# Odd mixers of a two-group decoder trunk: the bias of half of each v tile is added on VectorE instead of TensorE

### Which function is being tuned?

```python
def odd_mixer(h, w_in, b_in, ln_v_g, ln_v_b, w_s, b_s, w_out):
    n, length, _ = h.shape
    z = jax.nn.gelu(h @ w_in + b_in)
    u, v = jnp.split(z, 2, axis=-1)
    v = layernorm(v, ln_v_g, ln_v_b)
    t = min(length, CHUNK)
    ...
    ws = jnp.where(mask, w_s[:, :t, :t], 0).astype(v.dtype)
    vc = v.reshape(n, n_chunks, t, C_HEADS, C_HEAD_DIM)
    s = jnp.einsum('hts,bnshd->bnthd', ws, vc) + b_s[:, :t].T[None, None, :, :, None]
    s = s.reshape(n, length, D_C)
    y = (u * s) @ w_out
    return y, v[:, -t:]
```

### What was edited?

For every tile of v but the last one in a group's order, the bias matmul of the first half is left out, and the first of the eight products starts the accumulation. VectorE waits for the filled bank, adds the bias to it in place from a new tile that holds the bias on all partitions, and ScalarE's GELU waits for that addition. The addition of a tile comes behind the statistics of the tile before and ahead of the ticks. The new tile lies over a buffer of the even layers and is loaded once per odd layer, by one more transfer. The second half of each tile, and the last tile, keep their bias matmuls.

```diff
+def added_by_dve(b, i, g):
+
+    return g == 0 and i < tiles_of(b) - 1
...
+    ln_off = top["at"]
     ln_t = [place("ln%d" % i, (512,), F32) for i in range(2)]
+    vbb = place("vbb", (512,), F32, ln_off)
...
-                    pe.matmul(t[:, :], onesM[:, :], vbr[:, g * 512:(g + 1) * 512], start=True, stop=False)
+                    plain = added_by_dve(b, i, g)
+                    if not plain:
+                        pe.matmul(t[:, :], onesM[:, :], vbr[:, g * 512:(g + 1) * 512], start=True, stop=False)
                     for k in range(KC):
                         mm = pe.matmul(t[:, :], h[:, k, c0:c0 + 128], wt[:, 4 * k:4 * k + 4, :].rearrange(
-                            "p a b -> p (a b)"), start=False, stop=(k == KC - 1))
+                            "p a b -> p (a b)"), start=(plain and k == 0), stop=(k == KC - 1))
...
-                    act.wait_ge(*full("ov", b, l, ti, g))
+                    act.wait_ge(*(at("vb", b, l, ti) if added_by_dve(b, i, g) else full("ov", b, l, ti, g)))
...
+        def rows_biased(b, l, ti):
+            dve.wait_ge(*full("ov", b, l, ti, 0))
+            t = ps.tiles[ps.index("ov", b, l, ti, 0)]
+            dve.tensor_tensor(out=t[:, :], in0=t[:, :], in1=vbb[:, :], op=ALU.add).then_inc(*inc("vb", b, l, ti))
...
             tiles = tile_order(b)
+            if b == 0:
+                dve.wait_ge(*at("vbbload", o_))
+            rows_biased(b, l, tiles[0])
             for i, ti in enumerate(tiles):
...
                 dve.bn_aggr(out=stat[:, ti, 12:14], in_=stat[:, ti, 0:12]).then_inc(*inc("vvar", b, l, ti))
+                if i + 1 < len(tiles) and added_by_dve(b, i + 1, 0):
+                    rows_biased(b, l, tiles[i + 1])
                 tick(row_ticks(b, i))
...
+                sp.dma_start(out=vbb[:, :], in_=vb_d[o_:o_ + 1, 0:512].partition_broadcast(128)).then_inc(
+                    *inc("vbbload", o_, by=16))
```

More of the change, by code:

```diff
@@ L646, in odd @@
             tiles = tile_order(b)
-            for ti in tiles:
+            for i, ti in enumerate(tiles):
                 seg = seg_of(ti)
```

### Where does the old version spend its time?

How to read it: one execution, slowest core, us unless ns; L and a number is a source line. 1 busy time by engine, 2 the same in 40 slices (tenths; PEclk the granted TensorE clock), 3 DMA queues, 4 the chain that set the end, 5 groups by cost and what they waited for, 6 DMA issues and landing times.

```text
span 2944.7 us, 48017 instructions; the slowest of 8 cores (2933.1 to 2944.7 us)
## 1 busy us (share of the span) xinstructions
PE 2841.9 (97%) x16806; PEld 1367.4 (46%) x16806; DVE 1506.3 (51%) x2683; ACT 1011.6 (34%) x1755; POOL 239.4 (8%) x413
## 2 busy tenths in 40 slices
PE   4969999999999999999999999999999999999998
PEld 2434455544445445544444444545444544555443
DVE  2555753362457863353336676335444877334433
ACT  3355440240244550331225445033223445032121
POOL 2201000000010110000010001000000110000000
PEclk8989999999999999999999999999999999999999
DMA  8775466644425366634455456674344344333642
GB/s 176 164 150 120 77 131 126 133 86 74 83 66 95 71 124 128 131 72 74 84 103 100 92 103 119 127 135 79 72 74 85 73 86 72 72 64 81 132 76 86
DMA packets 57602, 294.38 MB, mean 100 GB/s; under 512 B 7572, under 2 KB 20884, under 8 KB 26904
## 3 DMA queue, kind: packets, MB, share of 16 engines
q0 software_dynamic: 38736, 256.89, 47.2%
q1 hardware_dynamic: 18632, 34.42, 4.1%
HBM read 498.34 MB, written 13.24 MB: 174 GB/s over the span
## 4 chain that ended last, share of the span: by engine, by line
PE 86%; DVE 4%; issue 4%; DMA 3%; ACT 2%; SPq 0%; DVEq 0%; ACTq 0%; POOL 0%; POOLq 0%
PE ps L452 77%; PE ps L661 4%; DMA ring<-w_d 3%; PE ps L551 2%; DVE tmp L1126 1%; ACT gat L882 1%; PE ps L497 1%; DVE x L1162 1%; PE ps L435 1%; PE ps L659 1%; SPq L1594 0%; PE ps L680 0%; ACT h L832 0%; PE ps L566 0%; DVE gat L1191 0%
## 5 line engine op out<-in xcount | busy, mean ns | idle before, releaser
L452 PE MATMUL ps<-h,ring 128*128 128x512 bf16 (+1 forms) x7232 | 1387.2, 351 | 21.2 <-DMA ring<-w_d 9.6
L452 PEld LDWEIGHTS ps<-h,ring 128*128 128x128 bf16 x7232 | 647.3, 98 | 723.3 <-issue 62.0
L452 PE MATMUL ps<-fbuf,ring 128*128 128x512 bf16 (+1 forms) x5120 | 948.7, 347 | 0.0
L882 ACT ACTIVATE gat<-ps 128x512 f32<-128x512 f32 (+1 forms) x714 | 375.1, 533 | 1033.9 <-PE ps L452 1005.3
L452 PEld LDWEIGHTS ps<-fbuf,ring 128*128 128x128 bf16 x5120 | 458.4, 98 | 491.0 <-issue 7.2
L1162 DVE SCALAR_TENSOR_TENSOR x<-ps,mods,x 128x512 f32<-128x512 f32 x384 | 287.9, 750 | 675.4 <-PE ps L452 673.4
L1521 DVE TENSOR_TENSOR fbuf<-gat 128x512 bf16<-128x512 f32 (+1 forms) x640 | 392.1, 624 | 442.4 <-ACT gat L882 434.9
L1637 POOL DMA_DIRECT2D ring<-w_d x228 | 123.4, 542 | 2409.2 <-PE ps L452 2236.8
L804 ACT ACTIVATE gat<-x 128x512 f32<-128x512 f32 (+1 forms) x262 | 148.2, 566 | 423.3 <-DVE x L1162 367.3
L452 PE MATMUL ps<-mo,ring 128*128 128x512 bf16 (+1 forms) x1280 | 243.9, 349 | 18.5 <-issue 11.5
L832 ACT ACTIVATE h<-tmp,mods 128x512 bf16<-128x512 f32 x248 | 176.9, 718 | 87.4 <-DVE tmp L1126 85.5
(11 more groups left out here) (116 smaller groups left out, 1144.3 us busy)
## 6 DMA issues: line engine op xcount, KB each, us to landing
ring<-w_d POOLq DMA_DIRECT2D x228, 1024.0 KB, 8.6
y_d<-x SPq DMA_DIRECT2D x6, 1024.0 KB, 4.3
stk<-a4b SPq DMA_DIRECT2D x32, 135.0 KB, 5.3
stk<-a SPq DMA_DIRECT2D x32, 135.0 KB, 6.8
x<-x_d POOLq DMA_DIRECT2D x2, 2048.0 KB, 28.6
x<-x_d SPq DMA_DIRECT2D x2, 2048.0 KB, 20.1
stk<-a4b POOLq DMA_DIRECT2D x16, 135.0 KB, 5.2
stk<-a POOLq DMA_DIRECT2D x16, 135.0 KB, 5.5
```

The lines of the kernel that those rows point to most:

```text
L452: mm = pe.matmul(t[:, 0:n], wt[:, tile * nk + k, :], src[:, k, c0:c0 + n], start=(k == 0), stop=(k == nk - 1))
L882: act.activation(out=t[:, 0:n], in_=bank[:, 0:n], func=func).then_inc(*inc(name, *key))
```

### How long did it take before?

| what | value |
|---|---|
| median of 3 runs | 2946.21 us (2946.12 to 2946.99) |
| profiled execution, its own time | 2946.29 us |
| its span on the slowest core | 2944.7 us (all cores: 2933.1 to 2944.7) |
| granted TensorE clock, by core | 0.990 to 0.995 |
| TensorE (PE) busy | 2841.9 us, 97% |
| VectorE (DVE) busy | 1506.3 us, 51% |
| ScalarE (ACT) busy | 1011.6 us, 34% |
| GpSimd (POOL) busy | 239.4 us, 8% |
| bias matmuls of v (line 659) | 68, of 34 tiles |

### What was expected?

The prediction took VectorE to pin the first group's output projection: +1.5 us there and -0.7 us in the second group, over two layers +1.6 us on 2946.2. It forecast 2947.5 us, range 2941.5 to 2952.

### Did it help?

Run time went up by 0.52%.

The changed kernel took 2964.02 us in the median of 13 runs, against 2947.88 us for the kernel before in the same comparison. The ratio is 1.0052, with a 95% interval of 1.0038 to 1.0066, so about 15 us more (1.0052 x 2946 less 2946; 11 to 19 us by the interval). The medians include some executions in which the cores of one die showed a lower granted clock and took longer, the ratio does not, so sizes are read from the ratio and from the traces. The time lies above the range of the prediction (2941.5 to 2952 us). The profiled execution took 2960.47 us. Here is the head of its page: span, busy time by engine.

What follows compares the result with a forecast made beforehand.

Steps and rivals of the forecast that it cites:

- One bias matmul takes 0.216 us and 30 of them go, 6.5 us of TensorE time: Rows of the two odd layers: TensorE never rests there, so removing 30 bias matmuls saves 6.5 us of pure TensorE time.
- An addition costs VectorE 0.7 us: Rows of the odd mixers: each addition in PSUM takes 0.7 us, about 5.6 us per nine-tile group, 4.9 per eight-tile group.
- In the first group VectorE ties down the output projection, so the gain is lost in waits: First group, gates and output projection: TensorE leaves the rows 1.7 us earlier, but its waits for VectorE take that gain.
- The additions of the first tiles fall into VectorE's idle time, and it ends the rows 1.8 us later, +1.5 us a layer: First group's rows: idle time takes early additions, the last four or so mostly delay VectorE, about 1.8 us; +1.5 us a layer.
- The second group keeps half of its 1.5 us of matmuls a layer: Second group of each odd layer: VectorE is less loaded, so half the matmul saving stays, -0.7 us a layer.
- The forecast's sum: Both odd layers together: 2 x (1.5 - 0.7) = +1.6 us on 2946.2 us, about no change.

### Why was the prediction wrong?

The prediction was 2947.5 us, about no change; measured was 1.0052 times the time before, some 15 us more. The main cause: the additions delay VectorE's sequence through the rows, and the stages behind the rows are timed by VectorE and not by TensorE. They cost 12.8 us on a core that is hit by nothing else: VectorE's instructions of the two odd layers took 413.0 us with the change and 400.2 us with the same matmuls removed and no addition made. Of this 9.7 us fall on the first group, nearly the whole time of its 16 additions (10.8 us), and 3.1 us on the second, a third of its 14 (9.5 us). The removed matmuls give 1.4 us back (401.6 us before), and 11.4 are left. The rest, 2 to 6.5 us, falls on half of the cores, which set the chip's time, and comes from a weight load that GpSimd issues later.

- **One bias matmul takes 0.216 us and 30 of them go, 6.5 us of TensorE time.** The count and the size are right, but little of the 6.5 us was to be had. With no addition in their place the least delayed cores gained 1.4 to 1.6 us and the chip nothing (ratio 1.0014, 0.9998 to 1.0029). With the additions there, keeping the matmuls as well changed 413.0 us to 413.4.
- **An addition costs VectorE 0.7 us.** Right: 0.675 us in the median. The Trainium skill, "VectorE: DVE Perf Modes", section on the TRN2 errata, has 691 ns for an fp32 addition of two tensors of 512 elements; the trace is within 3% of it for the one in PSUM (0.675), and 8% lower for the one from and to buffers in SBUF (0.639 in the median), where the measurement decides.
- **In the first group VectorE ties down the output projection, so the gain is lost in waits.** Right. TensorE's wait ahead of that projection stayed 1.5 to 1.9 us, whatever was removed from or added to its rows.
- **The additions of the first tiles fall into VectorE's idle time, and it ends the rows 1.8 us later, +1.5 us a layer.** This is the step that failed, and most of the miss: the first group took 4.7 us longer in layer 1 and 4.5 in layer 3, forecast 1.5. VectorE had 9.2 us of idle time between its first statistics and its first gate, and with seven additions of 0.675 us more in that stretch it still had 8.6. That idle time was not slack. VectorE waits there for ScalarE's GELU, 6.0 us in the first group of the first odd layer before the change, and ScalarE waits for earlier steps of VectorE: 7.6 us for the steps of the other norm and 6.0 us for the normalised rows that free a row buffer. It is a loop, in which time added on VectorE can lengthen the turn. One such turn, from the variance of one tile to that of the next, took 4.37 us before and 4.97 with the addition, with the same 0.74 us of waiting for the GELU in it. The loop is read from the traces; no run opened it.
- **Who waits for the addition was not priced.** The GELU waits for it, so it lengthens the loop also where VectorE itself would have had time. Additions of nearly the same length (0.639 us) with no one waiting for them cost 7.8 us instead of 12.8. The first addition of a group is the plainest case: the first statistics came 5.40 us behind the first product, and 3.96 us behind it both before and with additions that nobody waits for.
- **The second group keeps half of its 1.5 us of matmuls a layer.** Wrong in sign: it took 0.9 and 1.1 us more. Its end, too, hangs on VectorE: TensorE waits 1.3 us for the squares of the output projection's sums, where it had waited for nothing before. Even without any addition only 0.5 to 0.6 us came off here.
- **What the prediction didn't see.** GpSimd computes the reciprocal roots that VectorE waits for and also issues the weight loads, in one fixed sequence. The second half of the u weights comes behind the last root, so a late VectorE makes a late load. On four cores TensorE waited 1.6 to 3.2 us for it in each odd layer, and after five of these eight waits its clock ran at half for 3.4 us. Moving that one load ahead of the last root brought all cores to 413 us and the chip from 1.0052 to 1.0037 times the time before. The margin had been small: with the matmuls removed and nothing added TensorE came earlier, and on four cores it waited 1.3 to 2.3 us for the same load.

The forecast's sum has a slip of its own, which changes nothing here: it takes 1.5 us a layer where the step before it has 1.8, with no reason given, and comes to 2947.8 us where 2947.5 is forecast.

Why those four cores and not the others is only argued. They enter the odd layer some 6 to 10 us behind the others, and in the first odd layer their load took 10.3 to 11.2 us from issue to landing, where the same load on the cores ahead of them took 8.3 to 8.8: it meets the others' third load, which they issue at about the same moment. No run varied that.

### What carries over to other kernels?

Idle time between an engine's waits absorbs new work only if what it waits for doesn't hang, over other engines, on that engine's own earlier work; the test is to follow the waits around once and see whether they come back. New work for a helper engine is best priced twice, by its duration and by who waits for its result. When an engine is made late, look at everything in its followers' fixed sequences, weight loads above all, since they may be issued behind the work that now waits.

### What did the hardware show that was not expected?

TensorE's clock fell to half for 3.4 us after some short waits between busy stretches, down to 2.0 us, and not after others of the same length. Two waits of the changed kernel, each with the stretch behind it (the column behind the last count is the granted clock): core 6, where it fell, and core 5, where it did not.

```profile
2304.30:2306.30 2.00, 0.01 (x2) 0.04 (x1) 1.63 (x3) 0.00 (x0) 1.74 (x3) 1.00 0.30 33
2306.60:2310.00 3.40, 3.40 (x11) 1.31 (x11) 3.19 (x6) 1.38 (x2) 0.00 (x0) 0.50 0.88 164
```
```profile
2421.50:2423.80 2.30, 0.01 (x1) 0.04 (x2) 2.09 (x5) 1.20 (x2) 0.53 (x1) 1.00 0.87 164
2423.80:2427.20 3.40, 3.40 (x19) 1.68 (x20) 3.19 (x6) 0.69 (x1) 0.00 (x0) 1.00 0.99 207
```

On core 0 of the changed kernel TensorE stood for 2.73 us up to 999.5 us, and the granted clock of the next stretch was 0.66, a mix of its levels 2.4 and 1.2 GHz. Wait and fall together made the second group 3.3 and 3.4 us longer there (106.2 and 104.5 us in the two layers, against 102.9 and 101.1 on cores with neither), while core 5, which waited 1.9 and 2.3 us without a fall, lost 0.9 and 1.2 us. The Trainium skill, "TensorE: Matmul & The Clock Gate", part 1, says that the default state is throttled and that activity releases the throttle. The trace agrees as far as it goes: on core 0 the granted clock was 0.66 in the 5 us behind the wait and 1.00 in the next 5 us, with TensorE busy in both. It does not show why one wait of about 2 us is followed by a fall and another is not.

In this kernel a fall cost time only where TensorE set the pace. With the weight load moved ahead, six of the eight cores had one, in the first group's gates (core 0 at 2312 us), where TensorE waits for VectorE anyway, and these cores took the same 412.8 to 413.0 us as the two without.
